# The first 2,048 adaLN columns loaded as eight feature-chunk units and summed in one PSUM bank

### Which function is being tuned?

```python
cond = jax.nn.silu(c)
for layer in range(DEPTH):
    mod = cond @ p['w_ada'][layer] + p['b_ada'][layer]          # (9, 1024) @ (1024, 6144)
    sh1, sc1, g1, sh2, sc2, g2 = [m[:, None, :] for m in jnp.split(mod, 6, axis=-1)]
    h = rms_norm(x, p['norm1'][layer]) * (1 + sc1) + sh1
    if layer % 2 == 0:
        y, s_new, ca, cb = even_mixer(h, ...)                   # begins with h @ w_in
    else:
        ...                                                     # attention over the caches
    x = x + g1 * y
    h = rms_norm(x, p['norm2'][layer]) * (1 + sc2) + sh2
    x = x + g2 * hier_moe(h, ...)                               # 32 experts, weights read once
```

### What was edited?

The first 2,048 columns of `w_ada[0]` are no longer cut by columns but by features: unit c holds features 128c to 128c+127 of all 2,048 columns, in runs of 8 KB. Each unit is read by four matmuls of 512 columns, one in each strip of 32 columns of the array, and all eight units are summed in one bank, so that there is one copy by ScalarE, one group of four transposes (with `ident` in place of `fold`) and two additions by VectorE. Units 0 to 3 go to four slots of their own in the arena, where nothing lies yet, and units 4 to 7 to ring slots 0 to 3, so that none of the eight waits for a slot and two ring slots are left for `w_in_even`. TensorE's order is now: first columns, x, chunks 0 to 2, statistics, chunk 3, the other columns, the spread of the norm, chunks 4 to 7. Eight small loads (gains, gate columns, biases, router) are issued by GpSimd and no longer by ScalarE; GpSimd's zero fill of `combine` (2 x 2.5 MB) comes after the projection's twelfth tile instead of right behind the scaled input. GpSimd forms the scaled sample columns in two halves. ScalarE and VectorE split the first half unit of `w_in_even` at another place in their order. The other adaLN units of both layers hold half of the features of 512 columns (runs of 2 KB) and are read by four matmuls of 512 columns instead of eight of 256.

```diff
         SPLIT_UNITS = [7, 12]
+        HEAD_UNITS = 8
+
         def plan_head():
             fills("head", ("cols", 0), ("dve", ("cols", 0)))
             makes("head", "dve", ("cols", 0))
             makes("head", "act", ("cond",))
-            for u in range(0, HEAD_UNITS, 2):
-                ada_rows("head", 0, u)
-                if u:
-                    ada_turn("head", 0, u - 2)
-                if u == 2:
-                    for i in (1, 2):
-                        fills("head", ("cols", i), ("dve", ("cols", i)))
-                        makes("head", "dve", ("cols", i))
-                    for c in range(C):
-                        fills("head", ("x", c), ("dve", ("x", c)))
-                        makes("head", "dve", ("x", c))
-                        if c >= 2:
-                            makes("head", "dve", ("acc", "01", c - 1))
-                    makes("head", "dve", ("acc", "01", C - 1))
-                    makes("head", "act", ("squares",))
-                if u == 4:
-                    fills("head", ("stats",), ("act", "std01"))
-                    makes("head", "act", ("stats",))
-                    makes("head", "dve", ("root",))
-                if u == 6:
-                    fills("head", ("nbc",), ("dve", ("xn01", C - 1)))
-                    makes("head", "dve", ("stats",))
-            ada_turn("head", 0, HEAD_UNITS - 2)
+            for c in range(C):
+                fills("head", ("x", c), ("dve", ("x", c)))
+                makes("head", "dve", ("x", c))
+                if c >= 2:
+                    makes("head", "dve", ("acc", "01", c - 1))
+            makes("head", "dve", ("acc", "01", C - 1))
+            makes("head", "act", ("squares",))
+            fills("head", ("row", 0, 0), ("act", ("row", 0, 0)))
+            makes("head", "pe", ("chunk", 1), ("chunk", 2))
+            fills("head", ("stats",), ("act", "std01"))
+            makes("head", "act", ("stats",))
+            makes("head", "dve", ("root",))
+            makes("head", "pe", ("chunk", 3))
+            for i in (1, 2):
+                fills("head", ("cols", i), ("dve", ("cols", i)))
+                makes("head", "dve", ("cols", i))
+            fills("head", ("nbc",), ("dve", ("xn01", C - 1)))
+            makes("head", "dve", ("stats",))
+            makes("head", "pe", *[("chunk", c) for c in range(4, C)])
+            makes("head", "act", ("row", 0, 0))
+            ada_turn("head", 0, 0)
...
-        newest_unit, loads, spot = [None] * (R + 6), [0] * (R + 6), 0
+        HEAD_AT = [12 * EW, 12 * EW + 16 * T + 4 * EW]
+        NSLOT = R + 6 + 2 * len(HEAD_AT)
+        newest_unit, loads, spot = [None] * NSLOT, [0] * NSLOT, 0
...
+            a = (EXTRA_AT + HEAD_AT)[(s - R) // 2] if s >= R else 0
+            return ring[:, s:s + 2, :] if s < R else arena[:, a:a + 2 * U].rearrange("p (w n) -> p w n", w=2)
...
+            if n < 2 * len(HEAD_AT):
+                put(n, R + 6 + n)
+                continue
...
+        def ada_half(l, u):
+
+            c0 = 4 * (u % 2)
+            return I["w_ada"][l].rearrange("(c p) n -> p c n", p=P)[:, c0:c0 + 4, 512 * (u // 2):512 * (u // 2) + 512]
...
-                    for u in range(HEAD_UNITS):
-                        load(ada_unit(0, u), wide(I["w_ada"][0], 256 * u))
+                    for c in range(HEAD_UNITS):
+                        n = ada_unit(0, c)
+                        wait_slot(sp, n)
+                        sp.dma_start(place_of(n), I["w_ada"][0, P * c:P * c + P, 0:U]).then_inc(unit_loaded[slot_of[n]], 16)
                     for u in range(14):
                         load(unit_of["in"] + u, wide(I["w_in_even"][0], 256 * u if u < 8 else 256 * u + 8))
                     for n in range(HEAD_UNITS, HEAD_UNITS + 24):
-                        load(ada_unit(0, n), wide(I["w_ada"][n // 24], 256 * (n % 24)))
+                        load(ada_unit(0, n), ada_half(n // 24, n % 24), 512)
...
-                            load(ada_unit(1, u), wide(I["w_ada"][1], 256 * u))
+                            load(ada_unit(1, u), ada_half(1, u), 512)
...
-                    link(pool.tensor_tensor(hs, part, of_row, ALU.mult))
+                    shift = mod[:, l, j, :, 1:NCOND].unsqueeze(3).to_broadcast([P, C, NB, LS])
+                    for i in range(2):
+                        half = slice(4 * i, 4 * i + 4)
+                        link(pool.tensor_tensor(hs[:, half], part[:, half], of_row[:, half], ALU.mult))
+                        result("pool", ("hs01", i), pool.tensor_tensor(hs[:, half], hs[:, half], shift[:, half], ALU.add))
+                    return
...
+            with nc.allow_non_contiguous_dma(reason="a column of 128 gains"):
+                pool.dma_start(colsO[:, :], I["o_gain_a"].rearrange("a p -> p a")).then_inc(ld_small, 16)
+            pool.dma_start(wab[:, :, :], I["w_in_even"][0].rearrange("(c p) n -> p c n", p=P)[:, :, 2048:2056])\
+               .then_inc(ld_small, 16)
+            pool.dma_start(dtb[:, 0, :], I["dt_bias"][0:1].to_broadcast([P, 4])).then_inc(ld_small, 16)
+            pool.dma_start(dtb[:, 1, :], I["a_log"][0:1].to_broadcast([P, 4])).then_inc(ld_small, 16)
+            load_router(pool, 0, ld_small)
             after(pool, "dve", ("cols", 2))
...
             after(pool, "act", ("ext", 11))
+            for l in range(2):
+                pool.dma_start(combine[l].ap().rearrange("(a p) d -> p a d", p=P),
+                               I["amasks"][:, NACONST:NACONST + D].unsqueeze(1).to_broadcast([P, 2 * T // P, D]))\
+                    .then_inc(zeroed, 16)
...
-                    for c in range(C):
-                        strip = slice(CG * (c % NCG), CG * (c % NCG) + CG)
-                        ins = pe.matmul(B(k)[strip, 256 * v:256 * v + 256], condT[:, c, :],
-                                        slot(ada_unit(l, u + v))[:, c, :], start=(c < NCG), stop=(c >= C - NCG))
+                    for c in range(NCG):
+                        ins = pe.matmul(B(k)[CG * c:CG * c + CG, :], condT[:, NCG * v + c, :],
+                                        slot(ada_unit(l, u + v), 512)[:, c, :], start=(v == 0), stop=(v == 1))
+                filled(ins, k)
+
+            def head_chunk(c):
+
+                k = tile_of["row", 0, 0]
+                need_unit(pe, ada_unit(0, c))
+                for b in range(NCG):
+                    ins = pe.matmul(B(k)[CG * b:CG * b + CG, :], condT[:, c, :], place_of(ada_unit(0, c))[:, 512 * b:512 * b + 512],
+                                    start=(c == 0), stop=(c == C - 1))
+                if c == C - 1:
+                    filled(ins, k)
+
+            def head_turn():
+
+                k = tile_of["turn", 0, 0]
+                claim(pe, k)
+                after(pe, "act", ("row", 0, 0))
+                w = NCG * NCOND
+                for i in range(4):
+                    ins = pe.matmul(B(k)[:, w * i:w * i + w], modrow(0, 0)[:, P * i:P * i + P],
+                                    K("ident").rearrange("p (b r) -> p b r", b=NCG)[:, :, 0:NCOND], start=True, stop=True)
                 filled(ins, k)
 
             def head():
                 for what, *i in steps_of("head", "pe"):
+                    if what == "chunk":
+                        head_chunk(*i)
+                        continue
                     k = tile_of[(what, *i)]
                     if what == "cols":
                         rows, n, m = ((rowsM0, 26, C), (rowsA0, 28, 12), (rowsB0, 19, 4))[i[0]]
@@ -1301,10 +1348,12 @@
                         c, = i
                         pe.wait_ge(ld_x, 48)
                         transposes(k, [((a, a + n), xload[0:n, t, P * c:P * c + P]) for t, (a, n) in enumerate(TT)])
+                    elif what == "turn":
+                        head_turn()
                     else:
-                        if (what, *i) == ("row", 0, 0):
-                            after(pe, "act", ("cond",))
-                        ada_step(what, *i)
+                        after(pe, "act", ("cond",))
+                        claim(pe, k)
+                        head_chunk(0)
...
                 act.dma_start(dst, src).then_inc(ld_rows, 16)
-            with nc.allow_non_contiguous_dma(reason="a column of 128 gains"):
-                act.dma_start(colsO[:, :], I["o_gain_a"].rearrange("a p -> p a")).then_inc(ld_small, 16)
-            act.dma_start(wab[:, :, :], I["w_in_even"][0].rearrange("(c p) n -> p c n", p=P)[:, :, 2048:2056])\
-               .then_inc(ld_small, 16)
-            act.dma_start(dtb[:, 0, :], I["dt_bias"][0:1].to_broadcast([P, 4])).then_inc(ld_small, 16)
-            act.dma_start(dtb[:, 1, :], I["a_log"][0:1].to_broadcast([P, 4])).then_inc(ld_small, 16)
-            load_router(act, 0, ld_small)
...
-                split_half(l, 0)
                 if l == 0:
-                    split_half(l, 1)
                     after(act, "dve", "gain01")
+                else:
+                    split_half(l, 0)
```

(49 more changed lines are left out.)

### Where does the old version spend its time?

One profiled execution on the slowest core, in us unless ns is written; L12 is line 12 of the kernel. 1 busy time (PEld: TensorE's weight loads), 2 busy tenths in 40 slices (PEclk: granted clock), 3 DMA queues, 4 the chain that ended last, 5 costly groups with the idle time before them and its releaser, 6 DMA issues. The chain is left out here.

```text
span 1200.8 us, 16820 instructions
## 1 busy us (share of the span) xinstructions
PE 1051.9 (88%) x6966; PEld 688.0 (57%) x6966; DVE 410.6 (34%) x955; ACT 294.9 (25%) x580; POOL 97.3 (8%) x142
## 2 busy tenths in 40 slices
PE   2799999897898999889875999878897999899886
PEld 1599777784466444444424899655475544444435
DVE  0576443444325112111115432554425211111115
ACT  0574311121013111111103533544313111111114
POOL 0302000100100000000021100200001000000021
PEclk9699999998797999999986999999997999999997
DMA  9976222599462899999995454798681599999972
GB/s 278 343 238 193 87 71 70 175 295 325 164 257 98 332 420 421 421 421 419 422 369 163 125 161 156 241 324 305 216 369 36 240 421 420 421 421 420 420 323 64
DMA packets 129694, 332.19 MB, mean 277 GB/s; under 512 B 12270, under 2 KB 96270, under 8 KB 102982
## 3 DMA queue, kind: packets, MB, share of 16 engines
q1 hardware_dynamic: 115652, 304.87, 67.1%
q0 software_dynamic: 9152, 22.93, 5.7%
q10 hardware_dynamic: 4802, 3.18, 1.1%
HBM read 319.86 MB, written 26.42 MB: 288 GB/s over the span
## 5 line engine op out<-in xcount | busy, mean ns | idle before, releaser
L1636 PE MATMUL bank<-arena 128*64 128x512 f32 x768 | 230.2, 603 | 15.6 <-DMA arena<-in_w_exp_up_dram 9.6
L1636 PEld LDWEIGHTS bank<-arena 128*64 128x64 f32 x768 | 74.8, 139 | 123.6 <-issue 123.5
L1931 ACT ACTIVATE arena<-bank 128x512 f32<-128x512 f32 (+7 forms) x159 | 78.5, 525 | 195.6 <-PE bank L1604 48.1
L1636 PE MATMUL bank<-ring,arena 128*64 128x512 f32 x256 | 115.5, 605 | 12.0 <-DMA arena<-in_w_exp_up_dram 12.0
L1658 PE MATMUL bank<-ring,scratch 128*64 128x512 f32 x512 | 118.6, 606 | 1.3 <-issue 1.3
L1192 PE MATMUL bank<-hTh,wh 128*128 128x320 f32 x304 | 97.2, 320 | 10.5 <-DVE hTl L2353 9.5
L2302 DVE SCALAR_TENSOR_TENSOR scratch<-scratch,gslot,bank 128x256 f32<-128x256 f32 x32 | 21.7, 677 | 242.5 <-ACT scratch L2168 242.5
L1228 PE MATMUL bank<-hT,ring 128*128 128x320 f32 x352 | 98.0, 435 | 0.6 <-issue 0.6
L1193 PE MATMUL bank<-hTl,wh 128*128 128x320 f32 x304 | 96.1, 316 | 0.0
L1194 PE MATMUL bank<-hTh,wl 128*128 128x320 f32 x304 | 95.9, 316 | 0.0
L1228 PEld LDWEIGHTS bank<-hT,ring 128*128 128x128 f32 x352 | 66.0, 190 | 27.4 <-issue 1.3
(11 more groups left out here) (336 smaller groups left out, 1445.8 us busy)
## 6 DMA issues: line engine op xcount, KB each, us to landing
ring<-in_w_exp_down_dram SPq DMA_DIRECT2D x64, 1024.0 KB, 18.8
arena<-in_w_exp_gate_dram SPq DMA_DIRECT2D x48, 1024.0 KB, 16.2
arena<-in_w_exp_up_dram SPq DMA_DIRECT2D x48, 1024.0 KB, 18.3
ring<-in_w_ada_dram SPq DMA_DIRECT2D x44, 1024.0 KB, 9.4
ring<-in_w_exp_gate_dram SPq DMA_DIRECT2D x16, 1024.0 KB, 16.6
ring<-in_w_exp_up_dram SPq DMA_DIRECT2D x16, 1024.0 KB, 18.5
ring<-in_w_in_even_dram SPq DMA_DIRECT2D x14, 1024.0 KB, 7.1
ring<-in_w_qkv_odd_dram SPq DMA_DIRECT2D x8, 1024.0 KB, 13.8
```

The source lines that it names most:

```text
L1636: ins = pe.matmul(bank[GU_BANKS[h]][SLOTS * w:SLOTS * w + SLOTS, :].rearrange("p (w f) -> p w f", w=2), hg[:, q % 2, c, s0:s0 + SLOTS], we ...
L1931: return act.activation(dst, src, ACT.Copy)
```

### What were the times without the change?

| | before |
|---|---|
| median of 3 runs | 1207.31 us (1204.88 to 1208.36) |
| span of the profiled execution | 1200.8 us |
| mean granted TensorE clock | 0.942 |
| PE (matmul) busy | 1051.9 us, 88% |
| VectorE busy | 410.6 us, 34% |
| ScalarE busy | 294.9 us, 25% |
| GpSimd busy | 97.3 us, 8% |
| bytes moved by DMA, mean rate | 332.19 MB, 277 GB/s |

### Did it help?

The edit saved 1.6% of the run time.

| | before | after |
|---|---|---|
| median | 1206.1 us (4 runs, 1201.64 to 1208.36) | 1184.37 us (4 runs, 1181.79 to 1185.51) |
| ratio, with its 95% interval | | 0.9837 (0.9803 to 0.9871) |
| span of the profiled execution | 1200.8 us | 1183.6 us |
| mean granted TensorE clock | 0.942 | 0.945 |

The kernel became 1.6% faster, clear of the noise: about 20 us by the ratio, 17.2 us between the two profiled spans. In the later experiments the kernel before measured 1201.57 (12 runs) and 1202.05 us (13 runs); beside these the changed kernel's 1184.37 is 17 to 18 us less, as the spans say, so that some 2 to 4 us of the larger difference are the spread of the kernel before.

What follows compares the result with a forecast made beforehand. The prediction took the head's adaLN weight stream as the bound: first projection near 42 us in place of 56.8, 14 to 15 us saved, less one for x, giving 1193.5 us from 1206.1, range 1186.5 to 1200.5.

Steps and rivals of the forecast that it cites:

- x's landing: In the head, x shares the queues with larger runs and holds TensorE's order; one microsecond taken off the saving.
- the head's term: First projection starts near 42 us in place of 56.8, so 14 to 15 us are saved.
- the clock: TensorE, granted half clock as the first projection began, may stay there longer; each 10 us cost 5 us of work.
- the effect was taken to end with the head: From the first projection TensorE is busy without a gap, so the head's saving should reach the end; later adaLN units give nothing.
- the stream: In the head, 10.9 MB must land first, 32 us at 343 GB/s; last chunk there near 33.5 us.
- ScalarE's issue time: In the head, ScalarE issues loads until 19.30 us; the change takes this time away, with no size of its own.
- its rival: From the first projection, 40 us at half clock would take away 20 us, giving 1213 us; slower had chance 0.03.

### Why was the prediction wrong?

The prediction took the head for the whole effect: 14 to 15 us saved there, one off for x's landing, and no term for anything behind it. The measured change was 17.2 us by the profiled spans and about 20 by the ratio 0.9837 (0.9803 to 0.9871). It missed by a part that it did not have. Two of its steps were off in the other direction, the size of the head's term and the clock, whose loss was left out of the sum, so that the total came nearer than the steps deserve; that is luck.

**The cause of the measured outcome has two parts.** The first projection starts 11.9 us earlier (44.9 in place of 56.8 us), and in the eight attention steps, 700 us later, TensorE waits 5.2 us less, because the PSUM tiles there have come into other banks. The steps took 86.8 us in place of 93.4; 5.4 of the 6.6 us are the banks.

**Failed: the effect was taken to end with the head.** The sum had no term for a change in any later stage, and gave no reason why there could be none but that TensorE was busy there. The head fills six PSUM tiles fewer, and every later tile takes its bank from the same running counter. Before, the second half of the K transposes of an attention step fell into a bank of that step's own scores, and TensorE stood up to 1.8 us a step until VectorE had taken their maximum; with the new turn of the banks they run in that time, and 0.9 us a step are left, in front of other transposes whose bank is one of the scores' too. It is shown both ways. With the bank counter moved on by four ahead of the stage, in the changed kernel, it took 94.6 us and the kernel 1194.2. The same line in the kernel before made the stage 88.0 us in place of 93.4, at the same mean granted clock of 0.98, and the span 6.6 us shorter (by timed runs alone, 0.9981 with 0.9961 to 1.0002, that one is unclear). The one rival, the runs of 2 KB for the later adaLN units, is refuted: with 1 KB runs the stage stayed at 86.8 us and the ratio was 0.9871 (0.9850 to 0.9892), apart from the 0.9952 (0.9919 to 0.9984) of the counter moved on. Without these 5.4 us the time would by estimate have been near 1190 us, inside the range. The diff names no such effect, but it could be seen in it that the head's count of tiles fell from 21 to 15 and that the banks go by turn.

**The head: right in direction, its term 3 us too large.** The prediction let the stream set the head's end: last chunk at 33.5 us, projection at 42. The last chunk landed at 36.0 us, and that is 2.5 of the 2.9 us by which the start at 44.9 missed (its own terms, 32 us of stream and 2 of start, add up to 34 and not 33.5). The rate was right: from 2 us on 342 GB/s were moved until then, where 343 had been taken. The bytes were too few: by 36 us 11.7 MB had moved, not 10.9. The queue that brings the units had moved 9.2 MB, of which 8.4 are the adaLN units and 0.1 small loads. So, as an estimate, 0.7 MB or 2 us went to `w_in_even` units that were issued behind them, from 7.7 us on.

The stream was not the only limit. TensorE waited for x until 18.2, then had 19 us of work and met the last chunk without a further wait. With x behind the first three chunks the projection started at 53.4 us, 8.5 later: 4.3 by the order itself, 4.2 because the same matmuls then ran at a slower pace. In the run with the bank counter moved on, whose head is the same, x landed 1.6 us earlier, at 16.6; TensorE waited 1.9 us for the last chunk and the projection started at 44.9 all the same. So the two limits lay level, within a microsecond or two. In the kernel before, x's transposes, 7.4 us, stood behind four units, the last of which landed near 27 us. What the single units' new form, their own slots and the three rounds of copy and turn that fell away are worth each was not tried.

**ScalarE's issue time: named as a saving, but worth nothing by itself.** The prediction counted its end at 19.3 us among what is removed. Taking those issues from ScalarE in the kernel before left the projection's start at 56.8 us and the time unchanged (ratio 1.0020, 0.9987 to 1.0053), because TensorE then waited for units instead. Putting them back in the changed kernel cost all of the gain: 1204.8 us in one run beside 1201.6 for the kernel before, projection at 64.3. The two parts are worth little or less than nothing alone and much together, so a sum of single savings could not give the head.

On this the Trainium skill says, in "DMA: Bandwidth & Descriptors", section "Issuing engines are not separate DMA queues", that starting transfers from several engines only saves the sequencer's time for issuing, which it calls usually small relative to the transfer itself. By that rule the move to GpSimd should have been worth little. The kernel before agrees: the move alone gave nothing, and the rate of the first 20 us was 247 GB/s with it and 256 without. The changed kernel does not: there the same eight issues held ScalarE for 31.2 us (14.4 before, 5.6 on GpSimd), and TensorE stood for 15.3 us until the activation behind them had made the condition vectors.

**x lands later: the mechanism was named, its price was not that.** One microsecond was taken off for it. The last part of x landed at 18.2 us in place of 11.8 (issued at 2.1, 16.0 in place of 9.7 us to landing), and TensorE was idle for 8.1 us before it. The larger runs are only part of it. By single profiles x landed at 14.8 us with the new units and the small loads on ScalarE, at 14.0 with the old units and the small loads on GpSimd, and at 16.1 to 18.2 with both new. The end of the head hardly moved between 16.1 and 18.2, as the stream was as tight.

**The half clock: right as a risk, far smaller than its rival had it.** The rival had 40 us at half clock and 1213 us. In the split part of the first projection the mean granted clock was 0.88 against 0.94 and the part took 62.3 us in place of 58.5, so 3.8 us of the head's gain were given back between these two profiles. Over all profiles it is less: with the new units in the head 61.8 to 62.7 us in five profiles, with the old ones 58.5, 60.8 and 60.7 in three. That the start of this part in the new head draws more half clock is thus seen as about 2 us; why was not tested.

In later stages the clock gave back time. In the second layer's projection the same matmuls took 86.2 us in place of 88.6, at a granted clock of 1.00 and 0.98. As far as the runs show this is no effect of the change: the projection took 88.6 us with the later units in 1 KB runs and 88.4 with x behind three chunks, both with the new units in the head, and 86.1 and 86.2 in two kernels with the old ones. In the attention steps 1.2 of the 6.6 us go with the clock. Whether the banks have a part in that is open: with the banks of before it was 0.98, 0.98 and 0.96, with the new ones 1.00 in three profiles and 0.98 in two.

Between the two profiles the sum is 11.9 us for the head, less 3.8 of clock in the first projection, plus 2.4 of clock in the second, plus 5.4 for the banks and 1.2 of clock in the attention steps: 17.1, against 17.2 between the spans.

### What carries over to other kernels?

Where buffers or banks are handed out by a running counter, a change of the count anywhere turns every later assignment, and a false wait can come or go far from the edit: list for each hot tile whose bank it takes before forecasting, and in tuning try the turns of the counter by themselves. To size such a change, compare stages at the same granted clock. In a head where weights still stream in, put the matmuls whose inputs are small and land first ahead of those that wait for the stream, and count in what is queued behind the last needed load, as part of it can move before that load is complete. Don't let an engine that is needed early issue many small transfers behind large ones.

### What did the runs show of the hardware?

The time that an engine needs to issue a small load is no constant of the load: one broadcast of four values to 128 partitions held ScalarE's queue for 2.47 us behind 1 MB loads in runs of 1 KB and for 11.76 us behind such loads in runs of 8 KB, and GpSimd for 0.55 us in the latter case.

A load can take part of the rate from one issued ahead of it on the same queue. The first `w_in_even` unit was issued at 7.7 us, behind the last adaLN unit at 7.2, which was complete at 36.0. By then the queue of both, q1, had moved 9.16 MB, though all that was issued on it up to the last adaLN unit is 8.5 MB:

```profile
DMA packets 2725, 11.71 MB, mean 325 GB/s; under 512 B 447, under 2 KB 1131, under 8 KB 1700
...
q1 hardware_dynamic: 1858, 9.16, 71.2%
```

The granted clock of the profile and the pace of the matmuls can differ. In the changed kernel the rows by windows at the chunks' first and last matmuls are (the stretch, its length, the busy time of TensorE's matmuls with their records, then those of the weight loads and of VectorE, ScalarE and GpSimd; at the end the granted clock, the DMA share and GB/s)

```profile
26.00:28.00 2.00, 2.00 (x12) 0.39 (x8) 1.02 (x3) 0.47 (x1) 0.00 (x0) 1.00 0.99 414
...
34.00:36.00 2.00, 2.00 (x20) 0.52 (x16) 2.00 (x7) 0.00 (x0) 1.96 (x14) 1.00 1.08 363
```

with a granted clock of 1.00 in both, but 12 matmul records of 512 columns in 2 us in the first and 20 in the second. The groups of four weight loads that go with them come 0.85 us apart in the first and 0.43 in the second:

```profile
27.24 0.20 PEld L1311 LDWEIGHTS bank<-arena,condT 128*32 128x32 f32 x4 [0.66 <-issue]
28.09 0.20 PEld L1311 LDWEIGHTS bank<-arena,condT 128*32 128x32 f32 x4 [0.66 <-issue]
...
35.15 0.13 PEld L1311 LDWEIGHTS bank<-ring,condT 128*32 128x32 f32 x4 [0.30 <-issue]
35.58 0.13 PEld L1311 LDWEIGHTS bank<-ring,condT 128*32 128x32 f32 x4 [0.30 <-issue]
```

Twice as fast, so the first is the pace of the 1.2 GHz level and the second that of 2.4 GHz, after TensorE had worked without a gap since 18.2 us. Ahead of that it had been idle for 8 us. So in a head the matmuls' own durations are to be read beside that column.
